# Last layer and expert choice in two passes over half the sequence, on plain fp32 weights

## What was changed

The last layer, the norm behind it and the queries run twice, each time over 256 tokens. All weights of this layer are used whole as fp32: nothing is split, the tiles are loaded into four slots, and each of the layer's 83 tiles is loaded and multiplied once in each pass, with 256 tokens. Two output tiles share one PSUM bank. The mLSTM goes by pairs of heads, and its state and the keys and values of the attention are kept between the passes. The choice of experts for blocks 0 and 1 begins with the queries of pass one and goes on into pass two; from then on up to two gathers of down rows of these blocks are issued at each tick of pass two, each reduced by VectorE when four later ones have been issued. What is left of the 512 down gathers goes, with all 512 up gathers, into the expert stage, where the down gathers are spread evenly among the up gathers; the choice for blocks 2 and 3 runs in the background of the queries of pass two and of that stage. Row slots are 15 before; they are 7, later 9, in pass two and 17 in the expert stage.

```diff
-    plan += tiles_of("at_q", "w_in_2", 0, D) + tiles_of("at_k", "w_in_2", D, P) + tiles_of("at_v", "w_in_2", D + P, P)
-    plan += tiles_of("ml_qk", "w_in_2", 1280, D) + tiles_of("ml_v", "w_in_2", 2304, D)
-    plan += tiles_of("mo", "w_in_2", 3344, D) + tiles_of("ml_gates", "w_in_2", 3328, 16)
-    plan += tiles_of("ga", "w_in_2", 4368, D) + tiles_of("mix_att", "w_branch_attn", 0, D, True)
-    plan += tiles_of("gm", "w_in_2", 5392, D) + tiles_of("mix_ml", "w_branch_mlstm", 0, D)
-    return plan + tiles_of("out_2", "w_out_2", 0, D) + tiles_of("pq", "w_query", 0, D)
+    for r in range(2):
+        for what, name, n0, n in (("at_q", "w_in_2", 0, D), ("at_k", "w_in_2", D, P), ("at_v", "w_in_2", D + P, P),
+                                  ("ml_qk", "w_in_2", 1280, D), ("ml_v", "w_in_2", 2304, D), ("mo", "w_in_2", 3344, D),
+                                  ("ml_gates", "w_in_2", 3328, 16), ("ga", "w_in_2", 4368, D),
+                                  ("mix_att", "w_branch_attn", 0, D), ("gm", "w_in_2", 5392, D),
+                                  ("mix_ml", "w_branch_mlstm", 0, D), ("out_2", "w_out_2", 0, D),
+                                  ("pq", "w_query", 0, D)):
+            plan += tiles_of((what, r), name, n0, n, True)
+    return plan
...
-        if len(landed) < min(m + 4, len(tiles)) and not all(busy):
+        while len(landed) < min(m + WHOLE, len(tiles)) and not all(busy[i] for i in slots_of(len(landed))):
             load_ahead()
...
+    def half_linear(n, x, r, after, lo=6, hi=8):
+
+        for i in range(0, n // P, 2):
+            bank = o.bank(lo, hi)
+            both = min(2, n // P - i)
+            for c in range(both):
+                m = weights()
+                at = 0
+                for k in range(pace[0], KT, pace[0]):
+                    o.add("half_linear", m, at, k, x, r, c, i + c == 0, bank, landed[m])
+                    o.tick()
+                    at = k
+                o.add("half_linear", m, at, KT, x, r, c, i + c == 0, bank, landed[m])
+                if tiles[m][3]:
+                    busy[landed[m][0]] = False
+                if c + 1 < both:
+                    o.tick()
+            after(i // 2, bank)
+            o.tick()
+
...
+    def layer3(r):
+        half_linear(D, "h3", r, rotated(("at_q", r)))
+        half_linear(P, "h3", r, rotated(("at_k", r)))
+        half_linear(P, "h3", r, token_major(("at_v", r)))
+        until(("rotated", ("at_k", r), 0), ("turn", ("at_v", r), 0))
+        o.background(windowed(r))
+        half_linear(D, "h3", r, lambda i, bank: o.add("ml_copy", r, i, bank))
+        half_linear(D, "h3", r, token_major(("ml_v", r)))
+        half_linear(D, "h3", r, sigmoid_of(("mo", r)))
+        until(("windowed", r), ("sigmoid", ("mo", r), 3))
+        o.add("settle", ("mlstm", r))
+        gate_banks = o.that_bank(4), o.that_bank(5)
+        m = weights()
+        o.add("ml_gates", r, m, landed[m], *gate_banks)
+        busy[landed[m][0]] = False
+        o.add("ml_rows", r, *gate_banks, o.bank(4, 6), o.bank(4, 6))
+        o.add("settle", ("mlstm2", r))
+        if r:
+            until(("chosen", HB - 1))
+        o.background(*(in_turn(mlstm, (n, n + 2), r, n) for n in range(2)))
+        half_linear(D, "h3", r, sigmoid_of(("ga", r)))
+        half_linear(D, ("att", r), r, lambda i, bank: o.add("mix_att", r, i, bank))
+        half_linear(D, "h3", r, sigmoid_of(("gm", r)))
+        until(("mlstm", 2, r), ("mlstm", 3, r), ("sigmoid", ("gm", r), 3))
+        half_linear(D, ("hm", r), r, lambda i, bank: o.add("mix_ml", r, i, bank))
+        bank = o.that_bank(4)
+
+        def add_branch(i, b):
+            o.add("add_branch", r, i, b)
+            squares(3 + r, i, bank)
+
+        half_linear(D, ("mix", r), r, add_branch)
+        squares_done(3 + r, KT // 2 - 1)
+        o.add("norm_4", r, bank)
+
...
             o.add("scores", j, h, o.bank(4, 6), o.bank(4, 6))
             yield
             for half in range(2):
                 o.add("top_keys", j, h, half)
-                yield
             o.add("top_pairs", j, h)
             yield
         o.add("places", j)
         for q in range(2):
             o.add("pick_a", j, q)
-            yield
             o.add("pick_b", j, q)
             yield
         o.add("expert_index", j)
+        seen.add(("index", j))
         yield
         o.add("expert_gates", j)
-
-    def to_q(i, bank):
-        o.add("pq_copy", i, bank)
-        seen.add(("pq", i))
-
-    o.background(choose(0))
-    linear(D, "h4", to_q)
-    o.drain()
...
+    def early_rows():
+
+        o.add("early_slots")
+        while downs[0][0] < HB:
+            while ("index", downs[0][0]) not in seen or ("token_rows", 0) not in seen:
+                yield
+            if ("index", HB - 1) in seen and 9 not in ring:
+                ring.extend([9, 10])
+            for _ in range(ROWS_A_TICK):
+                if downs[0][0] < HB:
+                    next_down()
+                    if len(waiting) > LAG:
+                        use_down()
+            yield
+
+    o.add("rope_tables")
+    o.add("sinks")
+    o.add("keys_load")
+    squares_done(2)
+    o.add("norm_3", squares2)
+    pace[0] = KT
+    layer3(0)
+    o.background(in_turn(choose, range(HB)), token_rows(0))
+    queries(0)
+    rows_a = early_rows()
+    o.background(rows_a)
+    layer3(1)
+    o.background(in_turn(choose, range(HB, TB)))
+    queries(1)
+    if rows_a in o.running:
+        o.running.remove(rows_a)
+    until(*(("index", j) for j in range(HB)))
+    o.add("settle", "tail")
+    o.add("tail_slots")
+    ring += [s for s in range(8 + EARLY_SLOTS + 6) if s not in ring]
+
+
+    left, ups = len(downs), TB * P
+    for u in range(ups):
+        j, m = u // P, u % P
+        first = (j * P + m // TOPK * TOPK + TOPK) - (TB * P - left)
+        want = min(left, max((u + 1) * left // (ups - 2 * TOPK), first + TOPK // 2))
+        while left - len(downs) < want:
+            behind = left - len(downs) < first
+            if ("index", downs[0][0]) not in seen:
+                if not behind:
+                    break
+                o.tick()
+                continue
+            next_down()
+        while waiting and (len(waiting) > LAG or (waiting[0][0], waiting[0][1] // TOPK) <= (j, m // TOPK)):
+            use_down()
+        if u % 4 == 3:
+            o.tick()
+        weigh()
+        while (j, m // TOPK) not in weighed:
+            o.tick()
+            weigh()
+        if m == 0:
+            sums[j] = o.that_bank(2 * (j % 2)), o.that_bank(2 * (j % 2) + 1)
+        o.add("up", j, m, *fetch("up", j, m), sums[j])
+        if m == P - 1:
+            o.add("finish", j, sums[j])
     return o.items
...
-                    names = [("raw_free", *raw_at)] if tiles[m][3] else []
-                    t.then_inc(*pe.done(("linear", m), *names))
+                    t.then_inc(*pe.done(("linear", m)))
+
+            def half_linear(m, first, end, x, r, c, opens, bank, raw_at):
+                w = raw_tile(raw_at[0], P)
+                if first == 0:
+                    e.wait_ge(*at["weights", m])
+                    if c == 0:
+                        own(bank)
+                o = banks[bank[0]][:, W * c:W * c + W]
+                for k in range(first, end):
+                    if opens:
+                        e.wait_ge(*at["x", x, k])
+                    t = mm(o, w[:, k], half_input(x, r, k), k == 0, k == KT - 1)
+                if end == KT:
+                    t.then_inc(*pe.done(("linear", m), ("raw_free", *raw_at)))
...
+            def fetch(name, j, m, n, slot, before):
                 if m < 2:
                     e.wait_ge(*at["index", j])
-                if n >= GATHER_SLOTS:
-                    e.wait_ge(*at["row_used", n - GATHER_SLOTS])
+                if before is not None:
+                    e.wait_ge(*at["row_used", before])
+                elif slot in (9, 10):
+                    e.wait_ge(*at["index", HB - 1])
                 e.indirect_dma_start(
                     row_slot(slot), None, A[name],
-                    bass.IndirectOffsetOnAxis(ap=chosen[j % 2]["idx"].bitcast(U32)[:, m:m + 1], axis=0)).then_inc(
+                    bass.IndirectOffsetOnAxis(ap=chosen[j]["idx"].bitcast(U32)[:, m:m + 1], axis=0)).then_inc(
                         *row_in[slot].done(("row", n), by=16))
-
```

More of the change, by code:

```diff
@@ L25 @@
 RAW = 2
+WHOLE = 4
 SPLIT = 3
 EXP_LN_SET = 6
-GATHER_SLOTS = 15
-EARLY_SLOTS = 7
+W = T // 2
+HB = TB // 2
+EARLY_SLOTS = 3
+LAG = 4
+ROWS_A_TICK = 2
 LEVELS = 7
@@ L49, with items_of @@
 PARAM_N = _at
+def items_of(n):
+    return n // 4, n % 4
 class Points(dict):
@@ L117, in bank, with spare, hold, release @@
     def bank(self, lo=0, hi=8):
-        turn = self.turns[lo, hi] = self.turns.get((lo, hi), -1) + 1
-        return self.that_bank(lo + turn % (hi - lo))
+        while True:
+            turn = self.turns[lo, hi] = self.turns.get((lo, hi), -1) + 1
+            b = lo + turn % (hi - lo)
```

(163 more changed lines are left out.)

747 lines of the change are left out of this document (385 added, 362 removed).

## The computation

```python
def second_block(x, positions, ...):           # x: 512 tokens x 1024
    h = rmsnorm(x, norm1_gain)
    aq, ak, av, mq, mk, mv, mi, mf, mo, gate_a, gate_m = split_columns(h @ w_in)
    aq, ak = rope(rmsnorm(aq)), rope(rmsnorm(ak))          # 16 query heads, 2 key heads of 64
    att = sliding_window_attention(aq, ak, av, sinks)      # window 128: this block and the one before
    hm = mlstm_chunkwise(mq, mk, mv, i_pre, f_pre)         # 8 heads, a state carried along the sequence
    hm = rmsnorm(hm) * sigmoid(mo)
    mixed = sigmoid(gate_a) * (att @ w_branch_attn) + sigmoid(gate_m) * (hm @ w_branch_mlstm)
    x = x + mixed @ w_out
    return x + peer_ffn(rmsnorm(x, norm2_gain), ...)

def peer_ffn(xb, w_query, sub_keys, expert_down, expert_up):   # blocks of 128 tokens
    s = scores of (xb @ w_query) against 2 x 128 keys for each of 8 heads
    idx, gate = the 16 best of 128 x 128 experts for each token and head
    u = expert_down[idx]                                   # 128 rows of 1024 for each token
    act = gelu(einsum('td,thkd->thk', xb, u))
    vv = expert_up[idx]                                    # 128 more rows for each token
    return einsum('thk,thkd->td', gate * act, vv)
```

## Baseline

| what | value |
|---|---|
| time, median of 3 runs | 3341.49 us (3337.25 to 3343.59) |
| the profiled execution's own time | 3332.79 us |
| its span | 3331.0 us |
| TensorE matmul busy | 2666.5 us, 80% |
| VectorE busy | 1600.2 us, 48% |
| ScalarE busy | 996.7 us, 30% |
| GpSimd busy | 1463.5 us, 44% |
| moved by gathers (software queue) | 536.94 MB |
| moved by plain transfers (hardware queue) | 125.84 MB |
| busy share of the DMA engines up to about 1960 us, and from about 2000 us on | 0.0 to 0.5, and 0.9 or more |

### Profiler output for the unedited kernel

How to read it: one execution, slowest core, us unless ns; L and a number is a source line. 1 busy time by engine, 2 the same in 40 slices (tenths; PEclk the granted TensorE clock), 3 DMA queues, 4 the chain that set the end, 5 groups by cost and what they waited for, 6 DMA issues and landing times.

```text
span 3331.0 us, 28349 instructions
## 1 busy us (share of the span) xinstructions
PE 2666.5 (80%) x10044; PEld 1594.3 (48%) x10044; DVE 1600.2 (48%) x3036; ACT 996.7 (30%) x1821; POOL 1463.5 (44%) x1256
## 2 busy tenths in 40 slices
PE   4888789788897789968999846777777777777778
PEld 2576677566675557745557632222222232222223
DVE  4655653322222243333222387774677467744442
ACT  3543323344555243443224311111111111111111
POOL 1352322222110233311004327777777777777774
PEclk8899899899998999987999988999999999999999
DMA  5222303121110112101012229999999999999997
GB/s 190 103 100 80 99 1 108 57 64 57 32 32 19 54 57 76 58 26 32 14 56 94 71 72 409 409 402 409 410 409 404 409 410 409 393 409 410 409 409 316
DMA packets 183771, 664.59 MB, mean 200 GB/s; under 512 B 20176, under 2 KB 21584, under 8 KB 183504
## 3 DMA queue, kind: packets, MB, share of 16 engines
q0 software_dynamic: 147456, 536.94, 40.5%
q1 hardware_dynamic: 36176, 125.84, 11.7%
HBM read 660.60 MB, written 2.10 MB: 199 GB/s over the span
## 4 chain that ended last, share of the span: by engine, by line
DMA 22%; PE 15%; POOL 7%; DVE 7%; issue 3%; ACT 1%; ACTq 0%; DVEq 0%; POOLq 0%
DMA early_rows<-in_down,p_misc 8%; PE two_banks L847 8%; PE bank L847 7%; DMA late_rows<-in_down,p_misc 5%; DMA early_rows<-in_up,p_misc 4%; DMA late_rows<-in_up,p_misc 4%; POOL late_rows L2343 4%; POOL early_rows L2343 3%; DVE p_scr L1693 1%; DVE early_rows L2271 1%; DVE late_rows L2271 1%; DVE p_misc L2239 1%; DVE p_misc L2190 0%; DMA raw<-in_w_tiles 0%; DVE p_misc L2188 0%
## 5 line engine op out<-in xcount | busy, mean ns | idle before, releaser
L2311 POOL TENSOR_TENSOR w_low<-raw,w_high 128x1024 fp32r<-128x1024 f32 (+1 forms) x156 | 384.1, 2463 | 1284.0 <-ACT w_high L1245 1283.8
L847 PE MATMUL bank<-late_rows,p_misc 128*128 128x512 f32 x1088 | 530.3, 617 | 153.3 <-DMA late_rows<-in_up,p_misc 110.1
L847 PE MATMUL bank<-early_rows,p_misc 128*128 128x512 f32 x960 | 475.3, 621 | 189.4 <-DMA early_rows<-in_up,p_misc 166.7
L847 PE MATMUL two_banks<-x_high,w_high 128*128 128x512 f32 x1232 | 541.4, 439 | 68.5 <-DVE x_low L1693 30.1
L847 PE MATMUL two_banks<-x_low,w_high 128*128 128x512 f32 x1232 | 500.5, 406 | 0.0
L847 PE MATMUL two_banks<-x_high,w_low 128*128 128x512 f32 x1232 | 500.1, 406 | 0.0
L2271 DVE CUSTOM_DVE_ANT_0 late_rows<-late_rows,two_banks 128x1024 f32<-128x1024 f32 x272 | 330.3, 1219 | 260.4 <-DMA late_rows<-in_down,p_misc 259.8
L847 PEld LDWEIGHTS bank<-late_rows,p_misc 128*128 128x128 f32 x1088 | 189.0, 190 | 480.0 <-DMA late_rows<-in_up,p_misc 287.0
L847 PEld LDWEIGHTS bank<-early_rows,p_misc 128*128 128x128 f32 x960 | 167.1, 191 | 488.4 <-DMA early_rows<-in_up,p_misc 280.8
L2271 DVE CUSTOM_DVE_ANT_0 early_rows<-early_rows,two_banks 128x1024 f32<-128x1024 f32 x240 | 291.0, 1218 | 216.2 <-DMA early_rows<-in_down,p_misc 207.9
L1245 ACT ACTIVATE p_misc<-const,p_misc 128x128 f32<-128x128 f32 x512 | 192.3, 399 | 656.8 <-PE bank L847 616.2
(11 more groups left out here) (321 smaller groups left out, 3062.6 us busy)
## 6 DMA issues: line engine op xcount, KB each, us to landing
raw<-in_w_tiles SPq DMA_DIRECT2D x162, 512.0 KB, 3.6
raw<-in_w_ada_T SPq DMA_DIRECT2D x48, 512.0 KB, 4.4
late_rows<-in_down,p_misc POOLq DMA_INDIRECT x272, 13.4
late_rows<-in_up,p_misc POOLq DMA_INDIRECT x272, 14.4
early_rows<-in_down,p_misc POOLq DMA_INDIRECT x240, 13.2
early_rows<-in_up,p_misc POOLq DMA_INDIRECT x240, 14.0
xT<-in_xT SPq DMA_DIRECT2D x1, 2048.0 KB, 10.8
g_q<-in_w_ada_T SPq DMA_DIRECT2D x1, 2048.0 KB, 16.1
```

What stands on the lines that cost most here:

```text
L847: return e.matmul(o, l, r, start=start, stop=stop)
L2311: e.tensor_tensor(low, raw_tile(slot, n), high.bitcast(F32), ALU.subtract).then_inc(*pool.done(("weights", m), ("raw_free", slot, use)))
```

## Forecast, written ahead of the run

TensorE was taken to bound the last layer, the DMA engines the expert stage. 3341 + 180 (matmuls) + 40 (narrow steps, waits) - 229 (gathers moved) - 27 (idle) = 3305 us, 8 in 10 between 3215 and 3405 us.

## Timing with the edit

The edit hardly moved the run time (+0.34%).

The changed kernel takes 3352.71 us (median of 7 runs, 3344.65 to 3356.0) against 3340.52 us before (7 runs); the ratio is 1.0034, 95% interval 1.0023 to 1.0046. It is slower by a third of a per cent, where 3305 us and a faster kernel were forecast; the time lies within the stated range of 3215 to 3405 us, on the side that had a chance of 0.41. The profiled execution spans 3351.1 us (before 3331.0 us); that is 20 us apart, where the medians are 12 us apart, because the profiled execution of the kernel before took 3332.8 us, less than any of its seven runs.

A forecast was written before the change was run, and what follows sets the result against it.

The forecast's parts named there:

- the side that had a chance of 0.41: Whole kernel: the changed kernel is slower than the kernel before by over 0.2%, chance 0.41.
- an allowance for it: Last layer: second round of gates, norm and attention drain, and TensorE waiting behind 1.22 us VectorE reductions, add about 40 us.
- the layer's growth: Last layer in two passes: matmuls add 155 to 205 us, say 180; narrow steps and waits add about 40 us.
- the price of what is taken away from the stage of expert gathers: Expert stage: 176 gathers move into pass two at 1.30 us each, 229 us less; 848 gathers, 1103 us, stay.
- an idle stretch 27 us shorter: Before the expert gathers: the idle stretch of 32 us shrinks by 27 us.
- A 256-token record: Last layer's fp32 matmuls: a 256-token record steps 0.24 to 0.26 us, half a 512-token record's 0.478 us or slightly more.
- The danger named for the other side: Last layer: a 256-token record pays a fixed cost, steps 0.28 us; another 70 to 80 us, time ends at 3380 us.
- weight loads stay hidden: Last layer: weight loads stay hidden behind 4 us of matmuls each, also beside the gathers.

## Afterwards

### Why the prediction was wrong

**Main cause.** The kernel was expected to win 36 us and lost 12 us. Where the token rows lie is what tips it. Blocks 0 and 1 have theirs in SBUF since the change, all blocks had them in PSUM before. With the rows of block 1 copied back to PSUM for the expert stage, and nothing else changed, the kernel takes 3314.9 us, 0.65% faster than the kernel before, instead of 3352.7 us. VectorE's reduction of a gathered row of these blocks now has both operands in SBUF, and a gather that GpSimd issues beside it takes up to 2.0 us instead of 0.94 us. There was almost no slack: 0.94 us and 0.30 us between issues make 1.24 us, and the transfer of a gather's 512 KB takes 1.28 us at 409 GB/s. So slow issues show in the rate at once: 347 to 358 GB/s from 2300 to 2500 us, and 398 to 409 GB/s in that stretch with the rows in PSUM. With the token rows of all blocks in SBUF the time moved the other way, by 19 us. This was not the largest cost of the change: the time that the reductions themselves take in pass two, 58 us, is larger, but the forecast had put an allowance for it into the layer's growth, and that growth came out as forecast.

**The step that failed** was the price of what is taken away from the stage of expert gathers: 176 gathers moved ahead, each worth the stage's mean of 1.30 us, and an idle stretch 27 us shorter, 256 us in all. It assumed that the gathers left would keep the pace of the stage before. What lies behind the last query matmul shrank by 191 us only, 65 us less than forecast. Of these, 33 us are the slow issues (1180 us against 1147 us in the run with PSUM rows). Some 8 us are six gathers: 170 were issued during pass two, not 176. The other 24 us were not separated; around the end of pass two, from 2150 to 2180 us, the DMA engines moved only 210 GB/s, beside the choice for block 2. The price per gather had been taken from a stage whose reductions read PSUM, and it was carried to one where they do not.

**The layer's growth was right in sum by luck, and wrong in its terms.** The sum said 220 us more, 180 us for matmuls and 40 us for waits and a second round of narrow steps. Measured were 211 us: TensorE was busy 130 us longer, narrow matmuls of the second round included, and idle 81 us longer. A 256-token record was put at 0.24 to 0.26 us. Read as the prediction read its records, it steps 0.228 us (3.65 us for 16), and in a stretch of nothing but matmuls 0.215 us (233 in 50 us). So 166 tiles at the full clock take about 570 to 606 us, not 640 to 690 us, and against 486 us for the tiles before they add 84 to 120 us instead of 180 us. The danger named for the other side, a fixed cost that makes a record 0.28 us, did not come. The waits can be told apart by runs. From 1142 us on, where the traces of both kernels part, a layer in two passes with neither choice nor early gathers beside pass two would take 31 us to its first matmul, 423 us for pass one and 436 us for pass two, 890 us in all, against 818 us before, 72 us more. The choice of experts beside pass two adds 56 us. The early gathers add 82 us, of which 58 us are the reductions in VectorE's queue: cut to 16 columns, they let pass two end in 516 us instead of 574 us. They delay the attention most, where TensorE waited 13 us at a stretch instead of 6 us. Part of the 82 us is the clock: with the same matmul records in pass two TensorE was busy 17 us longer, its mean granted clock 0.85 instead of 0.90.

**Overlap was worth more than its transfer time.** With the early gathers left out, the kernel takes 3597.4 us. They save 245 us net: 82 us paid in pass two, 324 us got back behind it. That is 1.9 us for each of 170 gathers, more than the 1.30 us forecast. Down rows gathered ahead also let the expert stage run nearer to the DMA engines' pace from its start (342 GB/s from 2180 to 2300 us); without them this stage took 1504 us for 1024 gathers, where the kernel before took 1332 us from 1999 us on. Why it falls so low (waits of up rows on their weights, or the choice for blocks 2 and 3, now done early in the stage) stays open.

**That weight loads stay hidden** beside the gathers held, as far as the trace shows it. TensorE was idle 126 us in pass two; of that 78 us ended on ScalarE, 45 us on VectorE, and none on the landing of a weight tile. Most of the cost of the early gathers sits with VectorE, not with the DMA engines.

### What to carry to other kernels

Before moving an operand from PSUM to SBUF beside a stream of GpSimd-issued gathers, compare the issue's length beside operations with one and with two SBUF operands; where issue and transfer are nearly equal, slower issues show in the rate. Work moved beside a layer costs its time in the in-order queue of the engine that the layer waits for, so price each reduction there, and not only the transfers. A gain measured per piece in one stage holds for another only if the pieces meet the same neighbours.

### What the runs showed of the hardware that was not expected

- The length of a gather's issue on GpSimd depends on VectorE's operands: 0.94 us beside a reduction with one operand in PSUM, up to 1.99 us beside reductions with two in SBUF, 3.05 us beside a 2.29 us operation on two SBUF operands.
- The DMA engines' busy share hides a starved queue in part: it reads 0.96 at 358 GB/s and 1.03 at 409 GB/s.
- The two records of a whole fp32 product with 128 x 128 weights start 0.216 us apart with 256 columns and 0.43 us apart with 512, at a granted clock of 1.0; halving the columns cost TensorE nothing here. The 0.228 and 0.478 us read from short pieces of the chain contain the end of the last record.
- Waits cost TensorE twice: with the same 1986 matmul records in pass two it was busy 431 us at a mean granted clock of 0.90 and 448 us at 0.85, where the waits were 65 us longer.
